# Two layers of a hybrid diffusion backbone: the turn of the last normed tile placed behind the fourth query piece

**Profile.** The page is one execution under the profiler, slowest core; times in us unless marked ns, Lnnn a source line. Parts: engine busy times, 40 slices in busy tenths (PEclk is TensorE's granted clock), DMA queues, the critical chain, the costliest instruction groups (busy, mean ns, idle before and its releaser), DMA issues.

```text
span 5737.0 us, 63806 instructions
## 1 busy us (share of the span) xinstructions
PE 5117.8 (89%) x22682; PEld 3349.9 (58%) x22682; DVE 3642.8 (63%) x8046; ACT 1400.0 (24%) x3524; POOL 1558.9 (27%) x1540
## 2 busy tenths in 40 slices
PE   8899989988878999999997789989988768999997
PEld 4688555657644455555553478845566545656664
DVE  2654465546787887877675454454656777866655
ACT  1210133222574121111112211022322461111111
POOL 0000000000246565656561000000000155545552
PEclk9899899999889999999998789999889889999998
DMA  3000003314249999999995100001213269999996
GB/s 139 8 9 8 26 15 103 103 52 169 103 187 348 417 409 421 414 418 402 416 418 219 47 8 8 8 22 44 96 52 132 78 257 407 420 415 416 418 418 256
DMA packets 294045, 1191.38 MB, mean 208 GB/s; under 512 B 24800, under 2 KB 106976, under 8 KB 208224
## 3 DMA queue, kind: packets, MB, share of 16 engines
q0 software_dynamic: 92160, 671.13, 28.3%
q1 hardware_dynamic: 195808, 460.83, 21.8%
q10 hardware_dynamic: 5760, 55.33, 2.4%
HBM read 1135.81 MB, written 51.38 MB: 207 GB/s over the span
## 4 chain that ended last, share of the span: by engine, by line
PE 65%; DVE 15%; DMA 13%; ACT 3%; issue 2%; POOL 1%; ACTq 0%; DVEq 0%; SPq 0%; POOLq 0%
PE psum L540 64%; DMA arena<-in_ut 10%; DVE arena L1544 2%; DMA x_tokens<-in_uv,arena 1%; DVE arena L1907 1%; DVE x_tokens L1544 1%; DVE arena L1982 1%; DVE arena L1704 1%; DVE u_features L1550 1%; DMA arena<-in_uv,arena 1%; DVE arena L1553 1%; DVE arena L1702 1%; DMA arena<-gate_blocks 1%; ACT arena L1139 1%; DVE arena L1547 1%
## 5 line engine op out<-in xcount | busy, mean ns | idle before, releaser
L540 PE MATMUL psum<-arena 128*128 128x64 f32 (+4 forms) x8128 | 1383.7, 336 | 39.9 <-DVE arena L1907 23.9
L540 PE MATMUL psum<-u_features,weight_ring 128*128 128x256 f32 (+2 forms) x4672 | 1347.4, 440 | 13.4 <-DVE u_features L1550 6.8
L540 PEld LDWEIGHTS psum<-arena 128*128 128x128 f32 (+1 forms) x8128 | 981.6, 197 | 409.8 <-issue 303.1
L540 PEld LDWEIGHTS psum<-u_features,weight_ring 128*128 128x128 f32 x4672 | 881.4, 193 | 381.7 <-issue 177.5
L540 PE MATMUL psum<-u_features,arena 128*128 128x384 f32 (+1 forms) x2048 | 594.5, 445 | 69.2 <-DMA arena<-in_ut 60.6
L1522 POOL TENSOR_TENSOR arena<-consts 128x1 f32<-128x1 f32 x640 | 354.1, 553 | 1076.9 <-DVE y_features L1811 931.3
L540 PE MATMUL psum<-weight_ring,consts 128*128 128x512 f32 x1280 | 572.2, 594 | 5.5 <-DVE consts L1798 5.4
L540 PEld LDWEIGHTS psum<-u_features,arena 128*128 128x128 f32 x2048 | 400.1, 197 | 287.6 <-DMA arena<-in_ut 80.2
L1523 POOL DMA_INDIRECT arena<-in_uv,arena x358 | 538.8, 1505 | 101.5 <-POOL arena L1522 96.2
L1265 ACT ACTIVATE arena<-arena 128x1 f32<-128x1 f32 x640 | 129.8, 203 | 1737.6 <-DVE arena L1803 1736.0
L1803 DVE CUSTOM_DVE_ANT_0 arena<-arena,y_features 128x1024 f32<-128x1024 f32 x358 | 437.0, 1221 | 56.4 <-DMA arena<-in_uv,arena 55.2
(11 more groups left out here) (215 smaller groups left out, 5237.3 us busy)
## 6 DMA issues: line engine op xcount, KB each, us to landing
weight_ring<-in_ws SPq DMA_DIRECT2D x242, 512.0 KB, 3.5
weight_ring<-in_ut SPq DMA_DIRECT2D x128, 512.0 KB, 13.6
weight_ring<-in_uv SPq DMA_DIRECT2D x128, 512.0 KB, 18.5
arena<-in_ut SPq DMA_DIRECT2D x128, 512.0 KB, 22.3
arena<-in_uv SPq DMA_DIRECT2D x128, 512.0 KB, 12.6
gate_blocks<-arena ACTq DMA_DIRECT2D x20, 2048.0 KB, 7.7
arena<-gate_blocks SPq DMA_DIRECT2D x32, 768.0 KB, 34.5
arena<-gate_blocks SPq DMA_DIRECT2D x32, 512.0 KB, 29.5
```

Source lines behind the costliest of these rows:

```text
L540: return pe.matmul(o, w, x, start=first, stop=last, skip_group_check=True)
```

**Timings so far.**

- median of three runs: 5739.09 us (5734.59 to 5741.89)
- the profiled execution: 5738.8 us, span 5737.0 us, granted TensorE clock 0.94
- busy share of the span: TensorE 89%, VectorE 63%, POOL 27%, ScalarE 24%
- chain that ended last: TensorE 65%, VectorE 15%, DMA 13%, ScalarE 3%, issue 2%
- the opening of PEER, layer 0 and layer 1: from 1306 us and from 4359 us

**Computes.**

```python
for l in range(DEPTH):                       # DEPTH 2, 768 tokens (256 context, 512 latent), width 1024
    ...                                      # u, the three mixers, y
    x = layer_norm(DEEPNORM_ALPHA * x + g1 * (y_lat @ w_out[l]), ln1_w[l], ln1_b[l])
    x = layer_norm(DEEPNORM_ALPHA * x + g2 * peer_ffn(modulate(x, sh2, sc2), P), ln2_w[l], ln2_b[l])

def peer_ffn(u, P):
    q = (ub @ P['peer_wq']).reshape(t, PEER_HEADS, 2, PEER_QDIM // 2)
    s = jnp.einsum('thpd,pkd->thpk', q, P['peer_subkeys'])
    sv, si = lax.top_k(s, PEER_TOPK)         # per head and half; then top 16 of the 16 x 16 sums
    ...                                      # gather the picked experts' rows, gelu, weighted sum
```

**Modification.**

`turn_tile` of the last tile moves from behind query piece 1 to behind query piece 3 of the first part. ScalarE copies pieces 0 and 1 between the "mix" and the "ln2" statistics of the last tile, and leaves them out later.

```diff
                     if kind == "piece":
                         query_piece(l, n, c)
-                        if n == 0 and c == 1:
+                        if n == 0 and c == 3:
                             turn_tile(l, len(ts) - 1, ts[-1])
                         if c:
                             key_scores(l, n, c - 1)
...
                 for t in ts:
                     stats(l, "mix", [t], SQM)
+                    if t == ts[-1]:
+                        query_kept(l, 0, 0)
+                        query_kept(l, 0, 1)
                     stats(l, "ln2", [t], SQM)
...
                     if kind == "kept":
-                        query_kept(l, n, c)
+                        if n or c >= 2:
+                            query_kept(l, n, c)
                         if c:
                             scores_kept(l, n, c - 1)
```

**Outcome.** The kernel needs nearly the same time, 0.21% less.

The kernel with the change takes 5725.82 us (median of 13 runs, 5719.24 to 5733.45) against 5738.64 us before on the same chip (13 runs, 5732.41 to 5746.52): 12.8 us less, ratio 0.9979, 95% interval 0.9971 to 0.9988, or 7 to 17 us. The profiled execution has a span of 5723.6 us, 13.4 us under that of before.

A forecast was written before the change was run, and what follows sets the result against it. It took TensorE to bound the kernel where the change acts: piece 4 earlier by 7.8 us in layer 0 and 7.1 us in layer 1, 14.9 us, less 1.4 us, leaves 13.5 us, so 5725.5 us, range 5719 to 5732 us.

The forecast's parts named there:

- Two pieces fit into the wait, nearly exactly in layer 1: TensorE's waits before the turn, 12.46 us (layer 0) and 8.25 us (layer 1), hold pieces 2 and 3, 3.62 us each plus scores.
- ScalarE's copies of pieces 0 and 1 fall into its idle 4.48 us: On ScalarE during the last tile's statistics: both copies fit its idle 4.48 us, so the last tile is not later.
- the way to a slower kernel that was named: Piece 1 several us late: its copy on ScalarE delays the last tile in both layers, about 5743 us; slower had chance 0.04.
- Piece 4 is held by ScalarE: Behind the turn, piece 4 awaits ScalarE's score store and piece 2's copy; it starts 7.8 us (layer 0), 7.1 us (layer 1) earlier.
- From 14.9 us, 1.4 us are lost to the clock, in layer 0 alone: TensorE still pauses twice in layer 0; a first piece after a pause took 4.99 instead of 3.62 us, so 1.4 us is deducted.
- the 13.5 us forecast: Predicted gain over both layers: 14.9 us from piece 4 starting earlier, less 1.4 us for slow pieces after pauses.
- the prediction's own step on piece 4: Behind the turn in both layers: piece 4 needs piece 2 copied by ScalarE after the first score store, 1.6 us for storing, copying, multiplying.
- What is saved here reaches the end: From the turn through query pieces, searches, gathers and expert loop, each releases the next, none at a fixed time; the saving should survive.
- the forecast's 11.5 us (0.2%): Threshold for the whole kernel: faster by more than this had chance 0.68, within 0.2% had 0.28.

**Why the prediction was nearly right, and which term was off.**

The main cause of the 12.8 us is that two pieces of the PEER query (pieces 2 and 3, counted from 0), 3.62 us each, now run while TensorE would stand waiting for the last tile to be normed, in both layers: that wait, ahead of the transposes that turn the tile, fell from 12.46 to 4.43 us and from 8.25 to 0.45 us, and the pieces behind it, counted from piece 5, and the first search of the scores came 5.7 and 5.6 us earlier. With ScalarE's early copies alone the kernel took 5737.89 us and with the turn moved alone 5739.79 us, against 5737.58 us for the kernel before; with the copies and only one piece moved ahead, 5730.36 us. So neither half does it alone. That the second piece adds to the first is shown by the traces alone, where piece 5 came 8.0 us earlier in both layers together with one piece and 11.3 us with two; the intervals of the two times overlap.

Point by point:

- *Two pieces fit into the wait, nearly exactly in layer 1.* Right: 0.45 us of the wait were left there.
- *ScalarE's copies of pieces 0 and 1 fall into its idle 4.48 us, so the last tile is not later.* Right: 3.50 and 1.80 us of idle time were left before ScalarE's next sum, and the norming of the tile starts as far behind piece 0 as before (18.58 against 18.56 us in layer 0, 16.05 us both times in layer 1). So the way to a slower kernel that was named, a late piece 1 whose copy holds up the tile, did not come about; in layer 1 it was 1.80 us away. The copies also had to be there: with them behind the statistics TensorE waited 11.29 us for the first of them in layer 0.
- *Piece 4 is held by ScalarE, which first stores scores that wait for VectorE's last fetched input; from there 1.6 us.* Right within 0.3 us: 1.87 us in layer 0 and 1.40 us in layer 1. Piece 4 came 7.5 and 7.3 us earlier where 7.8 and 7.1 were forecast.
- *From 14.9 us, 1.4 us are lost to the clock, in layer 0 alone.* This term was mis-sized. Piece 4 took 5.42 us in layer 0 and 5.31 us in layer 1 instead of 3.62, which is 1.8 + 1.7 = 3.5 us, so the local gain was 11.3 us instead of the 13.5 us forecast. Layer 1 was put at nothing, although by the prediction's own step on piece 4 TensorE would wait behind the turn there too: in the old trace the turn ends at 4361.27 us, and piece 4 was forecast at 4363.3 us. The pauses of 0.45 us before the turn and 2.17 us behind it were enough: the granted clock averaged 0.66 of full over that piece in layer 0 and 0.68 in layer 1, between its two levels of 1.2 and 2.4 GHz, and with filler products in the pauses it was 1.00 in both and the piece took 3.62 us. In layer 0 the price was under-sized as well, at 1.4 instead of 1.8 us. The Trainium skill, "TensorE: Matmul & The Clock Gate", section "Part 1: The HAM clock gate (the "warmup" mystery)", says that "the default state is throttled, and activity releases the throttle"; the trace agrees in layer 0, with 0.50 in the turn behind 4.43 us of idleness and 1.00 from piece 5 on.
- *What is saved here reaches the end.* Right: layer 0 was 6.6 us ahead at the first load of gates and 7.7 us at layer 1's last norming, layer 1 8.2 us at its gates and 7.5 us at the end of the span.

The forecast of 5725.5 us lies 0.3 us from the measured 5725.82, and that closeness is luck: the terms miss by 2.2 us, and the runs scatter by 14 us. That 1.5 us more than the local 11.3 us came out (2.1 us more in the profiled executions) is not assigned to any cause; the interval of the ratio, 7 to 17 us, holds both. It also leaves open on which side of the forecast's 11.5 us (0.2%) the gain lies.

**What to carry to other kernels.**

When an engine waits in order for a long chain elsewhere, look for work further down its own queue whose inputs are ready, and then for the small step on another engine that would hold it up: here 0.4 us copies queued behind statistics decided whether the move was worth 12.8 us or nothing. Stop moving when the wait is full: the second piece moved left a hole where it had stood and was worth 3.3 us where the first was worth 8.0, because TensorE had nothing ready to run behind the turn and waited there for 1.29 and 2.17 us. On TensorE, count a slow first piece behind such a hole as part of the price, until a trace shows the full clock there: behind 2.17 us the piece took 5.31 us, but with the turn moved alone, where TensorE ran through to the end of the turn and paused only 0.89 us behind it, the piece took 3.62 us.

**What the runs showed of the hardware that was not expected.**

The length of the pause just before did not tell how slow the first piece behind it was. In layer 1 of the kernel before, TensorE idled 8.25 us, and piece 2, the first piece behind the turn, took 4.29 us; in the changed kernel it idled only 0.45 and 2.17 us around the turn, and the first piece behind took 5.31 us.

```profile
4361.92 4.29 PE L540 MATMUL psum<-u_features,weight_ring 128*128 128x256 f32 x16
```

What differed is where the low clock fell. Before, the turn itself ran at 0.50 and took 1.94 us instead of 1.06, so part of the price was paid there. In the changed kernel the clock was still 1.00 in the turn (1.06 us) and through the wait, and fell only when work had started again: it averaged 0.58 in the first 0.98 us of the piece, 0.50 in the next 2.00 us, and was back at 1.00 from 4361.20 us on. So the price of a pause can stand in a row behind the one that shows the idle time.
